# Fusing the input projection and the operands' stage of a hybrid decoder step into one block

### Which function is being tuned?

```python
xn = rmsnorm(x, p['g_mix'])
proj = xn @ p['w_in']
pa, pb, pc = proj[..., :A_COLS], proj[..., A_COLS:A_COLS + B_COLS], proj[..., A_COLS + B_COLS:]
# rwkv7_mix(pa): operands of the recurrence
s = (pa + (prev - pa) * p['mu_shift']).astype(jnp.float32)
w_log = -jax.nn.softplus(-(p['decay_w0'] + jnp.tanh(wd) @ p['decay_w2'])) - 0.5
decay = jnp.exp(-jnp.exp(w_log))
a = jax.nn.sigmoid(p['iclr_a0'] + ad @ p['iclr_a2'])
kk = hd(k * p['k_k'])
kk = kk * lax.rsqrt(jnp.maximum(jnp.sum(kk * kk, axis=-1, keepdims=True), 1e-24))
k = k * (1.0 + (a - 1.0) * p['k_a'])
# mla_mix(pb): operands of the attention
ckv = rmsnorm(pb[..., qr_end:c_end], p['kv_norm_g'])
q_rope = apply_rope(q_rope, cos[:, None], sin[:, None])
kr = apply_rope(pb[..., c_end:], cos, sin)
q_lat = jnp.einsum('bthd,chd->bthc', q_nope, p['w_uk'])
# pool_mix(pc): window means minus u, then @ pool_w, * pool_scale
```

### What does the change do?

One block instead of two.

The barrier between projection and operands' stage is gone, and all instructions of both are in one block. Tiles are reordered: the lora tile and the three latent tiles are the first full ones, then the six key and value tiles; the two pooling tiles are the first own ones, and receptance and gate tiles the last. A table, `AFTER`, says which small products TensorE runs behind which chunk of a tile: decay products `z`, sums of squares `lsum` and `hsum`, rope rotation `rot`, `pool`, and the spreading of the latents' norms `lwide` are put between tiles 4 and 15; the learning-rate products `zi`, the spreading of the keys' norms `hwide`, query spreading, latent queries, turned rows and the bonus come behind tile 18, 19 or 20 (18 is the last full tile, 19 and 20 are own ones). The tiles use eight banks once, then five in rotation. Gates, scans, squares, roots and reciprocals follow in ScalarE's and VectorE's queues between the projection's tiles; tables needed earlier are loaded earlier. Decays, key gates and normed keys now have two buffers each. The diff, cut to the orders of work:

```diff
-FULL = [("rwkv", 9, 1152, P)] + [("rwkv", m, m * P, P) for m in range(3, 9)]
-FULL += [("kv", j, A + 576 + KC * j, KC) for j in range(3)]
-SELF = [("rwkv", m, m * P, P) for m in (0, 1, 2, 10)] + [("pool", m, B + m * P, P) for m in range(2)]
-SELF += [("qn", m, A + m * P, P) for m in range(3)] + [("qr", 0, QR, P), ("qr", 1, QR + P, HD)]
+FULL = [("rwkv", 9, 1152, P)] + [("kv", j, A + 576 + KC * j, KC) for j in range(3)]
+FULL += [("rwkv", m, m * P, P) for m in range(3, 9)]
+SELF = [("pool", m, B + m * P, P) for m in range(2)] + [("qn", m, A + m * P, P) for m in range(3)]
+SELF += [("qr", 0, QR, P), ("qr", 1, QR + P, HD)] + [("rwkv", m, m * P, P) for m in (0, 1, 2, 10)]
...
+        PB = 5
...
+        AFTER = {
+            (4, 1): [("z", 0, 0)], (4, 2): [("z", 0, 1), ("lsum", 0, 0)], (5, 0): [("z", 0, 2)],
+            (6, 0): [("z", 1, 0)], (6, 1): [("z", 1, 1)], (6, 2): [("lsum", 1, 0)], (7, 0): [("z", 1, 2), ("pool", 0, 0)],
+            (8, 0): [("z", 2, 0)], (8, 1): [("z", 2, 1)], (8, 2): [("rot", 0, 0)],
+            (9, 0): [("z", 2, 2), ("rot", 1, 0), ("lsum", 2, 0)], (10, 0): [("rot", 2, 0)], (10, 1): [("pool", 1, 0)],
+            (11, 0): [("hsum", 0, 0)], (12, 0): [("lwide", 0, 0)], (12, 1): [("lwide", 1, 0)],
+            (13, 0): [("hsum", 1, 0)], (14, 0): [("lwide", 2, 0)], (15, 0): [("hsum", 2, 0)],
+            (18, 2): [("zi", 0, c) for c in range(3)],
+            (19, 0): [("hwide", 0, c) for c in range(3)] + [("zi", 1, c) for c in range(3)],
+            (20, 0): [("hwide", 1, c) for c in range(3)] + [("qspread", x, 0) for x in range(2)]
+            + [("query", x, 0) for x in range(3)] + [("zi", 2, c) for c in range(3)]
+            + [("hwide", 2, c) for c in range(3)] + [("qspread", x, 0) for x in range(2, 4)]
+            + [("query", x, 0) for x in range(3, 6)] + [("turn", i, 0) for i in range(TT)] + [("bonus", 0, 0)]}
+        steps = []
         for i in range(NTILE):
             for c in range(len(chunks_of(i))):
-                bank_no["tile", i, c] = len(groups)
-                groups.append(("tile", i, c))
-            if i == 0:
-                bank_no["sum", 0, 0] = len(groups)
-                groups.append(("sum", 0, 0))
+                steps.append(("tile", i, c))
+                if i == 0 and c == 2:
+                    steps.append(("sum", 0, 0))
+                steps += AFTER.get((i, c), [])
+
+
+        bank_no, users, emptied_by = {}, {}, {}
+        turns = {"p": 0, "s": 0, "zi": 0, "hwide": 0, "q": 0}
+        for x in steps:
+            kind = x[0]
+            if kind in ("tile", "sum"):
+                n = turns["p"]
+                turns["p"] += 1
+                b = n if n < 8 else (n - 8) % PB
+            elif kind in ("lsum", "hsum"):
+                b = 5
+            else:
+                ring, name = {"zi": ((5, 6, 7), "zi"), "hwide": ((4, 0, 1), "hwide"), "qspread": ((2, 3), "q"),
+                              "query": ((2, 3), "q"), "turn": ((2, 3), "q"), "bonus": ((2, 3), "q")
+                              }.get(kind, ((6, 7), "s"))
+                b = ring[turns[name] % len(ring)]
+                turns[name] += 1
+            bank_no[x] = b
+            if b in users:
+                emptied_by[x] = users[b]
+            users[b] = x
...
+                sp.dma_start(spread_x[0:3], I["c_spread"][0:3, NNORM * P:NNORM * P + 3 * P]).then_inc(s_spx, 16)
+                sp.dma_start(wraw[2], I["w_in"][2]).then_inc(s_w[2], 16)
+                sp.dma_start(w2, I["lora"]).then_inc(s_w2, 16)
+                sp.dma_start(cos[RR], I["c_rope"][:, 0]).then_inc(s_cs, 16)
+                for i in range(3, NTILE):
+                    raw_free(sp, i - NRAW)
                     sp.dma_start(wraw[i % NRAW], I["w_in"][i]).then_inc(s_w[i % NRAW], 16)
+                    if i == 4:
+                        sp.wait_ge(x_lo, KD)
+                        sp.wait_ge(x_own, KD)
+                        sp.dma_start(fresh, I["c_fresh"][:, 0:T]).then_inc(s_fr, 16)
+                        sp.wait_ge(x_sum, 1)
+                        sp.dma_start(sin[RR], I["c_rope"][:, 1]).then_inc(s_cs, 16)
...
+                tile_done(sp, LAST_FULL)
+                sp.dma_start(spread[0:2 * NNORM], I["c_spread"][:, 0:NNORM * P]).then_inc(s_sp, 16)
+                sp.dma_start(cos_own[RR], I["c_rope"][:, 0, O0:T]).then_inc(s_cso, 16)
+                sp.dma_start(sin_own[RR], I["c_rope"][:, 1, O0:T]).then_inc(s_cso, 16)
+                sp.dma_start(w_ukT, I["w_ukT"]).then_inc(s_uk, 16)
+                sp.wait_ge(p_mix, mixed_by[LAST_FULL])
...
+                pe.wait_ge(w_lo, 1)
+                first_tile()
+                for x in steps[4:]:
+                    kind, a, b = x
+                    if kind == "tile":
+                        tile(a, b)
+                        continue
+                    bank_free(pe, x)
+                    if kind in ("z", "zi"):
+                        lora(kind, a, b)
+                    elif kind == "hwide":
+                        head_wide(a, b)
+                    elif kind == "bonus":
+                        bonus_sum()
+                    else:
+                        {"lsum": latent_sum, "hsum": head_sum, "rot": rotated_key, "pool": pool_product,
+                         "lwide": latent_wide, "qspread": query_spread, "query": query, "turn": turned_rows}[kind](a)
...
+                split_hi(3)
+                act.wait_ge(p_mix, 1)
+                nc.scalar.activation(sT[0:HD, 9], sT[0:HD, 9], ACT.Tanh).then_inc(o_tw, 1)
+                latent_squares(0)
+                split_hi(4)
+                decay_gate(0)
+                latent_squares(1)
+                decay_gate(1)
+                split_hi(5)
+                pool_scaled(0)
+                latent_squares(2)
+                decay_gate(2)
+                split_hi(6)
+                latent_root()
+                pool_scaled(1)
+                key_squares(0)
+                split_hi(7)
+                key_squares(1)
+                split_hi(8)
+                key_squares(2)
+                split_hi(9)
+                key_root()
+                iclr_gate(0)
+                key_gate(0)
+                decays(0)
+                iclr_gate(1)
+                key_gate(1)
+                decays(1)
+                queries(range(3))
+                iclr_gate(2)
+                key_gate(2)
+                decays(2)
+                queries(range(3, 6))
+                act.wait_ge(o_done, 2)
+                for i in range(TT):
+                    turned_rows(i)
...
+                def decay_sums(m):
+
+                    if m == 0:
+                        dve.wait_ge(s_fr, 16)
+                    dve.wait_ge(o_lg, 3 * m + 3)
+                    link(dve.tensor_scalar(sT[:, m], sT[:, m], 1.0, None, ALU.add))
+                    dve.tensor_tensor_scan(sT[:, m, 0:T], fresh, sT[:, m, 0:T], 0.0, ALU.mult, ALU.add
+                                           ).then_inc(o_cum, 1)
...
-        new_stage()
...
-                link = chain(dve, o_st)
...
+                for i in range(LAST_FULL + 1):
+                    tile(i)
+                    if i in (5, 7, 9):
+                        decay_sums((i - 5) // 2)
+                    if i in (8, 9, 10):
+                        rotated_key(i - 8)
+                    if i == 10:
+                        dve.wait_ge(c_rt, 1)
+                        dve.reciprocal(lat_rn[0:3], lat_rn[0:3]).then_inc(c_ri, 1)
+                    if i in (12, 13, 14):
+                        latent_norms(i - 12)
+                    if i == 15:
+                        dve.wait_ge(o_rt, 1)
+                        dve.tensor_scalar(key_rn[0:2 * NNORM], key_rn[0:2 * NNORM], 1e-12, None, ALU.max
+                                          ).then_inc(o_cl, 1)
+                        dve.wait_ge(o_cl, 1)
+                        dve.reciprocal(key_rn[0:2 * NNORM], key_rn[0:2 * NNORM]).then_inc(o_nr, 1)
+                keys(0)
                 operands(0)
+                tile(LAST_FULL + 1)
+                tile(LAST_FULL + 2)
+                keys(1)
+                operands(1)
                 rope_queries(0)
+                keys(2)
+                operands(2)
                 rope_queries(1)
-                sums_and_keys(1)
-                normed_keys(1)
-                operands(1)
-                sums_and_keys(2)
-                normed_keys(2)
-                operands(2)
                 dve.wait_ge(o_bm, 1)
-                dve.tensor_tensor(bonus, tiled(PS[3][:, 0:3 * NO], 3), sT[:, 6:9, O0:T], ALU.mult)
+                dve.tensor_tensor(bonus, tiled(bank_of("bonus", 0, 0)[:, 0:3 * NO], 3), sT[:, 6:9, O0:T], ALU.mult)
```

More of the change, by code:

```diff
@@ L218, in build @@
         shift_out = keep.take("shift_out", 2 * A_TILES).rearrange("p (a m) -> p a m", a=2)
[L219 removed]
+        mix_words = keep.take("mixedT", KD * NF)
+        mixT = tiled(mix_words, KD)
         epsc = keep.take("eps", 4)
@@ L296, in build @@
```

(186 more changed lines are left out.)

642 lines of the change are left out of this document (265 added, 377 removed).

### Where does the old version spend its time?

One profiled execution on the slowest core, in us unless ns is written; L12 is line 12 of the kernel. 1 busy time (PEld: TensorE's weight loads), 2 busy tenths in 40 slices (PEclk: granted clock), 3 DMA queues, 4 the chain that ended last, 5 costly groups with the idle time before them and its releaser, 6 DMA issues. The chain is left out here.

```text
span 799.9 us, 15166 instructions; the slowest of 8 cores (765.9 to 799.9 us)
## 1 busy us (share of the span) xinstructions
PE 714.9 (89%) x6622; PEld 582.3 (73%) x6622; DVE 318.7 (40%) x705; ACT 162.3 (20%) x304; POOL 73.5 (9%) x154
## 2 busy tenths in 40 slices
PE   3799999989997778989988999899898979999996
PEld 3589999952454444577755877697687878999996
DVE  4747564225685311233244342435323134444202
ACT  6411010054333011121201321122213111111001
POOL 2200000035000333000200000000000001111000
PEclk9999999978555877757995797679969689999999
DMA  8222221221000221200300000000000599889800
GB/s 266 101 67 92 67 92 59 75 79 59 9 0 2 60 61 55 84 2 28 109 29 1 2 2 2 1 2 2 2 1 2 154 324 366 269 279 314 314 1 29
DMA packets 20171, 69.25 MB, mean 87 GB/s; under 512 B 3592, under 2 KB 4395, under 8 KB 20105
## 3 DMA queue, kind: packets, MB, share of 16 engines
q1 hardware_dynamic: 17417, 59.36, 22.7%
q0 software_dynamic: 2688, 8.92, 3.6%
HBM read 67.26 MB, written 1.01 MB: 85 GB/s over the span
## 5 line engine op out<-in xcount | busy, mean ns | idle before, releaser
L242 PE MATMUL bank<-normed_hi,w_in_hi 128*128 128x344 f32 x240 | 80.6, 336 | 17.5 <-DVE w_in_lo L470 10.8
L1852 PE MATMUL bank<-ffn_in,ffn_w 128*128 128x140 f32 (+1 forms) x704 | 85.3, 285 | 1.9 <-DVE ffn_in L1982 1.9
L1852 PEld LDWEIGHTS bank<-ffn_in,ffn_w 128*128 128x128 f32 x704 | 85.1, 193 | 2.1 <-DVE ffn_in L1982 2.1
L244 PE MATMUL bank<-normed_lo,w_in_hi 128*128 128x344 f32 x240 | 78.5, 327 | 0.0
L243 PE MATMUL bank<-normed_hi,w_in_lo 128*128 128x344 f32 x240 | 78.4, 327 | 0.0
L242 PEld LDWEIGHTS bank<-normed_hi,w_in_hi 128*128 128x128 f32 x240 | 46.7, 194 | 20.5 <-DVE w_in_lo L470 10.8
L243 PEld LDWEIGHTS bank<-normed_hi,w_in_lo 128*128 128x128 f32 x240 | 46.7, 195 | 0.0
L244 PEld LDWEIGHTS bank<-normed_lo,w_in_hi 128*128 128x128 f32 x240 | 46.7, 195 | 0.0
L1499 PE MATMUL bank<-latentsT,queries_catT 96*128 96x512 f32 x72 | 42.0, 728 | 0.0
L1852 PE MATMUL bank<-inner,ffn_w 128*128 128x138 f32 x352 | 41.7, 280 | 0.0
L1852 PEld LDWEIGHTS bank<-inner,ffn_w 128*128 128x128 f32 x352 | 41.6, 190 | 0.0
(11 more groups left out here) (294 smaller groups left out, 1167.4 us busy)
## 6 DMA issues: line engine op xcount, KB each, us to landing
ffn_w<-in_w_up SPq DMA_DIRECT2D x44, 512.0 KB, 5.8
ffn_w<-in_w_down SPq DMA_DIRECT2D x16, 704.0 KB, 8.9
w_in_raw<-in_w_in SPq DMA_DIRECT2D x21, 512.0 KB, 4.7
xT_raw<-in_xT SPq DMA_DIRECT2D x8, 516.0 KB, 11.5
ffn_w<-in_w_out SPq DMA_DIRECT2D x8, 512.0 KB, 10.2
constants<-in_c_const SPq DMA_DIRECT2D x1, 631.5 KB, 17.1
fresh<-in_c_fresh SPq DMA_DIRECT2D x1, 576.0 KB, 5.6
residual<-in_x_own SPq DMA_DIRECT2D x1, 560.0 KB, 9.2
```

Of the source, the lines that this page charges most:

```text
L242: pe.matmul(out, w[0], x[0], start=first, stop=False)
L244: return pe.matmul(out, w[0], x[1], start=False, stop=last)
L1852: last = pe.matmul(bank[:, 0:n], w[:, k], v, start=(k == 0 and half == 0), stop=(k == blocks_of(x) - 1 and (kind != "down" or half == 1)))
```

### How long did it take before?

| what | value |
|---|---|
| median of 3 runs | 803.92 us |
| profiled execution: its time, and the span of the core shown | 801.68 us, 799.9 us |
| spans of the eight cores | 765.9 to 799.9 us |
| PE (TensorE) busy over the span | 714.9 us (89%) |
| DVE (VectorE), ACT (ScalarE), POOL (GpSimd) busy | 318.7, 162.3, 73.5 us |
| last instructions of the projection | about 167 us |
| first instruction of the operands' stage | 168.4 us |
| its last product on TensorE ends | 252.9 us |
| first product of the stage behind it | 256.4 us |

### What was expected?

TensorE was taken to bound projection and operands' stage. Terms of -87 + 48 + 20 + 3 - 1.5 = -17.5 us, about -19 us with a better clock, gave 785 us, range 774 to 799 us.

### Faster or slower?

New time over old: 1.0281, so slower.

The changed kernel takes 826.25 us (median of 4 runs, 825.52 to 838.23) against 806.35 us for the kernel before (median of 4 runs, 800.36 to 809.25): a ratio of 1.0281, with a 95% interval from 1.0192 to 1.0369. It is slower, by about 20 us, where 785 us was predicted.

A forecast was written before the change was run, and what follows sets the result against it.

The forecast's parts named there:

- both stretches are bound by TensorE: Projection and operands' stage: TensorE never idles in the first and is busy 78.1 of 87.5 us in the second.
- moved products lengthen the projection: Projection: TensorE was full there, so about 33 us of its work taken from the operands' stage lengthens it.
- this would cost 20 us: Projection: 32 or so moved products at 0.6 us each, priced at full clock, add about 20 us.
- The sum: Projection and operands' stage together: -87 + 48 + 20 + 3 - 1.5 = -17.5 us, about -19 us with a better clock.
- stalls would add 3 us: Projection: the five-bank rotation and VectorE's fuller queue add 3 us of stalls.
- the stretch behind the last full tile shrinks to 48 us: Behind the last full tile: 45 us of TensorE's time remain, 48 us with waits, against 87 us before.
- the barrier gives 1.5 us besides: Between projection and operands' stage: removing the barrier saves another 1.5 us.
- The strongest way to the other side: Queues couple, TensorE loses 1 to 2 us per full tile, tail stays 60 us: about 812 us; slower by over 1%: 0.05.

### Why was the prediction wrong?

The change was forecast at 785 us and took 826.25, 2.8% more than the kernel before. Step by step:

- **That both stretches are bound by TensorE, and that moved products lengthen the projection: right.** TensorE was busy for all of the 120 us between 40 and 160 us of the kernel before. With the 35 small products alone added to that kernel, unused and waiting for nothing, it took 833.45 us against 806.34: the projection grew by 27.6 us.
- **That this would cost 20 us: too low, it was 27.6.** The sum took 32 products at 0.6 us, from a row where three such products (six records) ran one behind another in 1.90 us. There are 35, and put between projection chunks they cost 0.79 us each on average, with what they cost their neighbours.
- **That stalls would add 3 us: this is the step that failed.** They added about 28 us: of the 55.8 us by which the projection grew (121.6 to 177.4), 27.6 are the products. TensorE waited 17.4 us in five places, and the chunks and small products behind the waits lost another 10.4 us to the lower clock (a chunk took up to 5.60 us instead of 4.04; the same pieces are compared with the run of the products alone). The 3 us were put down to the five-bank rotation and a fuller VectorE queue without a look at what that queue waits for. **The main cause of the slower time is a loop:** an own tile of the projection frees one of three raw weight buffers, the next load starts only then, ScalarE's and VectorE's weight splits wait for it, the small gates, norms and rope products stand behind the splits in the same in-order queues, and TensorE, whose order is now fixed too, waits for them. With a fourth raw buffer and nothing else changed the kernel took 809.4 us instead of 826.25, the projection 155.9 us instead of 177.4, and four of the five waits were gone; the tiles still went round over five banks.
- **That the stretch behind the last full tile shrinks to 48 us: right in what the stretch could be, wrong for this kernel.** It took 60.9 us (90.4 before, counted from the last full tile; the sum had 87). TensorE waited 9.3 and 5.6 us for rope products that VectorE's queue had behind keys and operands of another head group. With these moved ahead alone the kernel took 814.01 us and the stretch 50.2; with a fourth buffer as well, 48.8.
- **That the barrier gives 1.5 us besides: counted twice.** TensorE's wait of 1.58 us at that barrier lies inside the 87 us that were already taken off.
- **The strongest way to the other side came nearest, and was right in part.** It had the in-order queues couple, the clock lost in the interrupted projection and a stretch of 60 us behind it, 812 us in all; a slower kernel got a chance of 0.05. The coupling ran the other way round: it had weight splits wait behind gates and scans, 1 to 2 us at each of ten full tiles, where in fact gates and rope products waited behind splits whose load was late, 1.7 to 5.8 us in five places, and the five banks that it also named were not the cause. Nothing in the profile spoke against it; the diff had it in plain sight, with `split_hi` and `split_lo` between gates and scans in the new queue orders and the load waiting for the own tile three places back. The sum went by each engine's amount of work, where VectorE had room in every stretch, and not by what each queue's head waits for.

What the sum described is a kernel with these couplings removed: with the fourth buffer and the earlier rope products it took 791.3 us, with one more small product ahead of its split 786.73, against 805.22 for the kernel before in the same comparison. That the last one comes so near to 785 us is in part luck: its projection was 30 us longer than before where the sum had 23, its stretch behind took 45.9 us where it had 48, and the rest of the span was 6 us shorter, for which the sum had nothing.

The Trainium skill, in "Perfetto Trace Analysis", section "Optimization Strategy", says that interleaving regimes may help where the most-contended engine changes over time, and that consistent bubbles "can mean there isn't enough SBUF/PSUM for the next tile to be allocated (buffer count, tile sizes)". The runs bear out the second: five bubbles, and one more buffer took four of them. The condition of the first was not met here: TensorE was the most-contended engine on both sides (120 of 120 us, and 78.1 of 87.5 us), so the gain could only come from idle time and from the clock.

Not settled: the rest of the span, behind the bonus product, was 5.6 us shorter than before (541.4 against 547.0 us). 1.5 of it is the shorter wait at the next barrier (1.99 against 3.47 us). The remainder may be scatter: among the four cores of the die that holds the slowest core this rest ranged from 540.0 to 547.0 us before and from 537.8 to 541.5 after, and no run here takes it apart. Nor did a run tell the 3.0 us at the start apart from scatter (tile 2 starts between 40.7 and 43.9 us on the slowest cores of the eight traces).

### What carries over to other kernels?

When work of another stage is put into a pipeline, follow each in-order queue entry by entry and ask what its head waits for: a small operation behind a weight split inherits the split's wait for its load, and if the bound engine waits for the small operation, that slack is gone. Buffers that were enough when nothing hung on the load may be one too few then. Price products moved into a full engine by a row where such products stand between large ones, not by one where they run in series, and expect that the pieces behind a wait may run at the lower clock.

### What did the runs show of the hardware?

- Small fp32 products put between chunks of the projection cost more than in series. The 35 of them (two of 138 columns, the others of 344 or 384) lengthened it by 27.6 us at full clock, 0.79 us each. From start to next start a single decay product took 0.84 us and a group of three sums of squares 1.83 or 2.04 us (0.61 or 0.68 each), and a chunk between two decay products took 3.97 us against 3.77 us for the same chunk in the kernel before. Timeline of the kernel before with the 35 products added:

```profile
99.51 0.43 PE L242 MATMUL bank<-normed_hi,w_in_hi 128*128 128x344 f32 x1
...
103.48 0.91 PE L340 MATMUL bank<-constants 64*128 64x384 f32 x2
104.32 0.42 PE L242 MATMUL bank<-normed_hi,w_in_hi 128*128 128x344 f32 x1
```

- The clock fell behind short waits: a chunk of 24 products took 4.04 us as a rule, 5.57 us behind a wait of 1.7 us (changed kernel), and 5.53 us behind one of 3.4 us (with the fourth raw buffer). The Trainium skill ("TensorE: Matmul & The Clock Gate", section "What's actually happening") says that the throttled state is the default and that activity releases it. The trace agrees: in the changed kernel, from 120 to 140 us, TensorE was busy for 14.19 of 20 us and the mean granted clock was 0.74, between the levels of 1.2 and 2.4 GHz; from 200 to 220 us it never idled, and the clock was 1.00.
- The same short wait does not always cost the clock. In the kernel with a fourth raw buffer, earlier rope queries and the one rope product ahead of its weight split, every core had the wait of 1.0 us, with the same products around it; on six cores the clock stayed at 1.00, on the other two the chunk behind took 5.07 and 5.93 us.
- The clock also fell where TensorE did not wait at all. With the fourth raw buffer and the earlier rope queries, behind the last full tile, it ran learning-rate products, an own tile and spread key norms without a break, and its granted clock went from 1.00 to 0.50: the second own tile took 4.47 us, the first 2.37. Its busy time by stretch:

```profile
208.00:216.00 8.00, 8.00 (x23) 5.38 (x22) 7.76 (x28) 3.57 (x4) 6.62 (x6) 0.50 0.23 66
```
